# A later start for GpSimd's small loads in a two-block transformer kernel

## The chip, the cores and the metric

The kernel runs on one core of a Trainium2 chip. The metric is device time in microseconds: the median over several executions of the same program. A profiled execution gives the trace from which all rows below come; its times count from the first instruction of the span.

## The reference, cut to what matters

All is computed in float32 on one sequence of 256 tokens with a model width of 1024. Two layers of a first block (attention plus gated feed-forward) are followed by two layers of a second block. A layer of the second block is

```
x = x + 0.5 * swiglu(rmsnorm(x, ffn1_norm[l]), ffn1_wg[l], ffn1_wu[l], ffn1_wd[l])
h = rmsnorm(x, mix_norm[l]) @ w_in[l]
...   # three attention mixers on slices of h, with small weights:
...   # mla_w_uq, mla_w_ukv, mla_q_norm, mla_kv_norm, diff_lq/lk, diff_sub_norm, nsa_phi, nsa_pe
x = x + o @ w_out[l]
x = x + 0.5 * swiglu(rmsnorm(x, ffn2_norm[l]), ffn2_wg[l], ffn2_wu[l], ffn2_wd[l])

swiglu(x, wg, wu, wd) = (silu(x @ wg) * (x @ wu)) @ wd      # width 2816
```

So there are six feed-forward parts: one in each layer of the first block, and an opening one (ffn1) and a closing one (ffn2) in each layer of the second. The small weights of the attention block are first needed when the opening part is over.

## The kernel before, in words

Weights stream from memory in units of 1 MB. A feed-forward part has 42 units (FU). Most come through a ring of three buffers (raw, loaded on SyncE's DMA queue, L727). ScalarE rounds each unit to a high half (w_hi, L1016), VectorE makes the low half (w_lo, L1649), and TensorE multiplies activations with both (L2781 and L2785 for gate and up, L2657 to L2659 for down). Three products instead of one keep float32 accuracy.

The up and gate weights of six of the eleven column groups are not multiplied directly but "folded", two groups at a time: four quarters (fold_raw: LEFT, UPPER, LOWER, RIGHT, loaded at L732) are added by VectorE in four ways (L1816, L1823, L1832, L1840), and seven smaller products (L2870, L2871, L2874) replace eight. Of the places inside a part, units 0 to 3 are gate and up of groups 0 and 1, units 7 to 14 the first fold (with a down unit among them), unit 16 is up of group 5, unit 28 is up of group 8 (UP_AT[8]), units 31 to 38 the third fold, and 39 to 41 the last three units of the down-projection. At the start of a part SyncE issues several ring units and, as soon as their space is free, all four quarters of the first fold; later folds' quarters are issued as the earlier ones have been consumed.

Every unit that TensorE has finished adds one to the semaphore unit_used, counted over the whole program; lo_ready and hi_ready count the halves in the same way. Each engine runs its own list of instructions in program order and waits on such semaphores.

GpSimd's list is short. For each norm it turns a sum of squares into a reciprocal root (L844, L848). In each layer of the second block, right behind the power for the opening feed-forward part's norm, it waits for a condition and then issues ten transfers of attention weights (L969: uq, ukv, small, lamv) and six more (L978: phi1, phi2 and pe_rows for k and for v) on its own DMA queue, the software queue; in layer 0 two memsets follow. Next in its list is the power of the mixing norm, which needs the whole feed-forward part to be over. VectorE waits for the ten transfers in prepare (the lambda products, L2425), TensorE for the six in latents and for the ten in latent_queries.

The condition before is met at once: in layer 0 the rows of this part's norm have been prepared, in layer 1 the attention output of layer 0 has been turned. So the 16 transfers are issued while the part's first units run.

Of the kernel before, what the change touches and what calls it, by code (L numbers as in the profile page):

```python
# [46 lines left out]
UP_AT = {0: 1, 1: 3, 2: 6, 5: 16, 8: 28}  # L47
# [228 lines left out]
def build(nc, a, noted):  # L276

    with ExitStack() as ctx:
# [142 lines left out]
        ffns, second_units = [], []  # L421
# [79 lines left out]
        def sem(name):  # L501
            return ctx.enter_context(nc.semaphore(name))

        def sig(name):
            return Signal(name, sem(name), noted)
# [10 lines left out]
        hi_ready, lo_ready, unit_used = sem("hi_ready"), sem("lo_ready"), sem("unit_used")  # L516
# [23 lines left out]
        rows_ready, turned, turned_hi, turned_lo = (  # L540
            sig(n) for n in ("rows_ready", "turned", "turned_hi", "turned_lo"))
        proj_out, prep_ready, small_act = sig("proj_out"), sig("prep_ready"), sig("small_act")
# [147 lines left out]
        def _(sp):  # L690
# [46 lines left out]
            while u < TOTAL:  # L737
                if u not in starts:
                    load(u, units[u])
                    u += 1  # L740
                    continue
                (_, wg, wu, wd, _), f = starts[u]

                def load_gate(g):
# [84 lines left out]
        def _(pool):  # L829
            def zero(view, key):  # L830
                pool.memset(view, 0.0).then_inc(pool_order.sem, pool_order.mark(key))
# [8 lines left out]
            def power(scales, key, source=squares):  # L840

                pool.wait_ge(source.sem, source.at(key))
                for lo, hi, n in scales:
                    pool.tensor_scalar(sumsq[:, lo:hi], sumsq[:, lo:hi], 1.0 / n, EPS, ALU.mult,  # L844
                                       ALU.add).then_inc(pool_order.sem, pool_order.mark())
                pool.wait_ge(pool_order.sem, pool_order.n)
                lo, hi = scales[0][0], scales[-1][1]
                pool.tensor_tensor(rstd[:, lo:hi], sumsq[:, lo:hi], half[:, lo:hi], ALU.pow)\  # L848
                    .then_inc(rstd_ready.sem, rstd_ready.mark(key))
# [4 lines left out]
            def blocks(l, w):  # L854

                pool.wait_ge(heads_out_a.sem, heads_out_a.at((l, True, ("kc 1", "vc 1")[w])))
                if w == 0:
                    pool.wait_ge(prep_ready.sem, prep_ready.at(("pe_t", l)))
                else:
                    pool.wait_ge(heads_normed.sem, heads_normed.at(("window keys", l)))  # L860
                b4 = blk[w][:, :].rearrange("p (o g n) -> p g n o", o=16, g=B_G)
                for q in range(2):
                    rows_ = slice(HD * q, HD * (q + 1))
                    kc = kcv_t[:, SEQ * (2 * w + 1 - q):SEQ * (2 * w + 3 - q)].rearrange("p (g s) -> p g s", g=B_G)
                    for c in range(2):
                        seg = kc[rows_, :, 16 * c:16 * c + 240].rearrange("p g (n o l) -> p g n o l", o=8, l=2)
                        term = pe_t[rows_, 16 * w + 8 * c:16 * w + 8 * c + 8]
                        for g in range(B_G):
                            pool.tensor_tensor(
                                b4[rows_, g, :, 8 * c:8 * c + 8], seg[:, g, :, :, q],  # L870
                                term.unsqueeze(1).to_broadcast([HD, N_CMP, 8]), ALU.add)\
                                .then_inc(blocks_ready.sem, blocks_ready.mark((l, w)))

            def rotate_keys(l):

                pool.wait_ge(small_act.sem, small_act.at("angles"))
                pool.wait_ge(blocks_ready.sem, blocks_ready.at((l, 0)))
                pool.wait_ge(proj_out.sem, proj_out.at(("unit", second_units[l] + len(GROUP_OF2) - 1)))
                cos, sin = (w[:, :].rearrange("p (t f) -> p t f", t=NT)[:, :, 16:24].unsqueeze(2)
                            .to_broadcast([P, NT, B_G, 8]) for w in (cos2, sin2))  # L880

                def steps(i, col):
                    v = heads(proj[:, :, col:col + B_G * HD], B_G)
                    x1, x2 = v[:, :, :, 0:8], v[:, :, :, 8:16]
                    t1, t2 = (uq[:, o:o + 32].rearrange("p (t h f) -> p t h f", t=NT, h=B_G)
                              for o in (64 * i, 64 * i + 32))
                    return [(t1, x1, sin, ALU.mult), (t2, x2, sin, ALU.mult), (x1, x1, cos, ALU.mult),
                            (x1, x1, t2, ALU.subtract), (x2, x2, cos, ALU.mult), (x2, x2, t1, ALU.add)]
                for i, pair in enumerate(zip(steps(0, B_KS), steps(1, B_KW))):
                    for out, in0, in1, op in pair:  # L890
                        if i:
                            pool.wait_ge(heads_normed.sem, heads_normed.n - 1)
                        pool.tensor_tensor(out, in0, in1, op)\
                            .then_inc(heads_normed.sem, heads_normed.mark(("window keys", l)))
# [25 lines left out]
            def norm(j, source=squares):  # L920
                c = norm_column(j)
                power([(c, c + 2, D)], ("norm", j), source)
# [27 lines left out]
            for l in range(2):  # L950
                norm(9 + 3 * l)

                if l:
                    pool.wait_ge(turned_lo.sem, turned_lo.at(("o2", 0, 7)))
                else:
                    pool.wait_ge(prep_ready.sem, prep_ready.at(("rows", ("ffn1", 0), 3)))
                for dst, src in (
                    (uq[:, 0:576], a["mla_w_uq_2"][l, 0:P, :]),
                    (uq[0:HD, 576:1152], a["mla_w_uq_2"][l, P:A_QR, :]),
                    (ukv[:, :], a["mla_w_ukv_2"][l]),  # L960
                    (small[:, 0:A_QR], a["mla_q_norm_2"][l].partition_broadcast(P)),
                    (small[:, A_QR:A_QR + A_KVR], a["mla_kv_norm_2"][l].partition_broadcast(P)),
                    (small[:, A_QR + A_KVR:], a["diff_sub_norm_2"][l].partition_broadcast(P)),
                    (lamv[:, 0:32], a["diff_lq1_2"][l].partition_broadcast(P)),
                    (lamv[:, 32:64], a["diff_lk1_2"][l].partition_broadcast(P)),
                    (lamv[:, 64:96], a["diff_lq2_2"][l].partition_broadcast(P)),
                    (lamv[:, 96:128], a["diff_lk2_2"][l].partition_broadcast(P)),
                ):
                    pool.dma_start(dst, src).then_inc(layer_landed, 16)  # L969
                for w, which in enumerate("kv"):  # L970
                    for dst, src in (
                        (phi1[w][:, :].rearrange("p (o n) -> p o n", n=HD),
                         a[f"nsa_phi_{which}1_2"][l].rearrange("(o p) n -> p o n", p=P)),
                        (phi2[HD * w:HD * (w + 1), 0:HD], a[f"nsa_phi_{which}2_2"][l]),
                        (pe_rows[0:16, P * w:P * (w + 1)],
                         a[f"nsa_pe_{which}_2"][l].rearrange("(o l) d -> o (l d)", l=2)),
                    ):
                        pool.dma_start(dst, src).then_inc(phi_landed, 16)  # L978
                if l == 0:
                    for view in (k_cmp[:, :], v_cmp[:, :]):  # L980
                        zero(view, "zero2")
                norm(10 + 3 * l)
                power([(12, 14, A_QR), (14, 16, A_KVR)], ("latent", l))
                blocks(l, 0)
                rotate_keys(l)
                blocks(l, 1)
                for c in (6, 7):
                    power([(4 * c - 8, 4 * c - 4, HD)], ("sub", l, c), head_squares)
                norm(11 + 3 * l)
# [16 lines left out]
        def _(act):  # L1006
# [139 lines left out]

            def ffn(f):
                u0, _, _, _, last = ffns[f]
                base = NP * f

# [488 lines left out]
        def _(dve):  # L1639
# [87 lines left out]

            def ffn(f):
                u0, _, _, _, last = ffns[f]
                base, hidden_base = NP * f, NG * f  # L1730

# [1702 lines left out]
```

## Time and profile before

| | |
|---|---|
| median of three runs | 1578.75 us (1578.44 to 1578.83) |
| span of the profiled execution, first to last instruction | 1575.8 us |
| TensorE matmuls busy | 1548.6 us, 98% of the span |
| VectorE / ScalarE / GpSimd busy | 1331.5 / 989.4 / 93.4 us |
| mean granted TensorE clock | 0.998 of full speed |
| moved by the DMA engines | 270.84 MB, of it 7.09 MB on the software queue |

The profiled execution's own time was not recorded apart from its span; the runs shown lie about 2.95 us above that span. Busy time counts an engine's instructions, not its waits; a part of the program is slow where TensorE stands still or its clock is granted only in part.

### The profile page before, as it was taken

To read this page: it belongs to the slowest core of one execution; us is meant where nothing else is said; L and a number is where in the kernel's file an instruction comes from. 1 tells how busy PE (TensorE), PEld (TensorE's weight loads), DVE (VectorE), ACT (ScalarE), POOL (GpSimd) and SP (SyncE) were. 2 spreads that over 40 slices of the span, in tenths; PEclk is the share of its full clock that TensorE was granted. 3 is DMA by queue.
4 is the path that set the end of the run, shared out by engine and by line. 5 is a ranking of instruction groups with operands and counts; after the bars stand their busy time and mean duration, and the time that the engine had idled before them with its cause. 6 is when DMAs were issued, how large, how long until landed. Compare 5 with 4: busy or idle time off the path is not lost.

```text
span 1575.8 us, 21205 instructions
## 1 busy us (share of the span) xinstructions
PE 1548.6 (98%) x8276; PEld 1281.0 (81%) x8276; DVE 1331.5 (84%) x1438; ACT 989.4 (63%) x1382; POOL 93.4 (6%) x184
## 2 busy tenths in 40 slices
PE   9999999999999999999999999999999999999998
PEld 8778888877888887888877888888788877788886
DVE  6869999786999988999758599998899866789997
ACT  7756666675666665666558566665556556666564
POOL 1000000030000030000030000002000003000000
PEclk9999999999999999999999999999999999999999
DMA  8326663623665367563540365637555452074561
GB/s 292 133 81 241 240 214 108 203 83 130 241 240 190 107 194 249 211 239 112 183 134 2 110 241 211 230 118 237 194 213 213 134 186 81 2 240 162 212 214 54
DMA packets 150771, 270.84 MB, mean 172 GB/s; under 512 B 4968, under 2 KB 73824, under 8 KB 150672
## 3 DMA queue, kind: packets, MB, share of 16 engines
q1 hardware_dynamic: 147696, 261.87, 48.3%
q0 software_dynamic: 2544, 7.09, 1.7%
q8 instruction: 66, 1.08, 0.3%
q10 hardware_dynamic: 432, 0.53, 0.1%
q14 instruction: 33, 0.27, 0.1%
HBM read 268.42 MB, written 1.05 MB: 171 GB/s over the span
## 4 chain that ended last, share of the span: by engine, by line
PE 89%; DVE 5%; ACT 2%; DMA 2%; issue 1%; SPq 0%; POOL 0%; POOLq 0%; DVEq 0%; ACTq 0%
PE pair L2781 12%; PE bank L2657 8%; PE bank L2659 8%; PE bank L2658 8%; PE pair L2870 7%; PE pair L2874 7%; PE pair L2871 7%; PE pair L2785 6%; PE bank L2751 6%; PE bank L2724 3%; PE pair L3138 2%; DMA fold_raw<-in_ffn_wu 2%; PE bank L3189 1%; PE bank L3159 1%; PE pair L2657 1%
## 5 line engine op out<-in xcount | busy, mean ns | idle before, releaser
L1649 DVE TENSOR_TENSOR w_lo<-raw,w_hi 128x2048 fp32r<-128x2048 f32 (+2 forms) x185 | 419.5, 2276 | 61.4 <-ACT w_hi L1016 60.2
L1016 ACT ACTIVATE w_hi<-raw 128x2048 fp32r<-128x2048 f32 (+2 forms) x189 | 358.7, 1904 | 110.6 <-PE bank L2659 46.8
L1016 ACT ACTIVATE w_hi<-fold_raw 128x2048 fp32r<-128x2048 f32 x108 | 206.9, 1916 | 72.4 <-PE pair L2785 32.9
L1649 DVE TENSOR_TENSOR w_lo<-fold_raw,w_hi 128x2048 fp32r<-128x2048 f32 x108 | 246.0, 2288 | 1.5 <-ACT w_hi L1016 1.1
L2781 PE MATMUL pair<-xt,w_hi 128*128 128x512 f32 x912 | 221.7, 394 | 0.1
L2657 PE MATMUL bank<-w_hi,hid_hi 128*128 128x512 f32 x528 | 206.9, 392 | 1.5 <-DVE w_lo L1649 1.5
L2658 PE MATMUL bank<-w_hi,hid_lo 128*128 128x512 f32 x528 | 205.7, 390 | 0.0
L2659 PE MATMUL bank<-w_lo,hid_hi 128*128 128x512 f32 x528 | 205.6, 389 | 0.0
L2781 PEld LDWEIGHTS pair<-xt,w_hi 128*128 128x128 f32 x912 | 167.7, 188 | 33.3 <-issue 0.5
L2785 PEld LDWEIGHTS pair<-xt,w_lo 128*128 128x128 f32 x912 | 118.1, 191 | 5.2
L2785 PE MATMUL pair<-xt,w_lo 128*128 128x256 f32 x912 | 119.7, 283 | 0.0
L2657 PEld LDWEIGHTS bank<-w_hi,hid_hi 128*128 128x128 f32 x528 | 99.2, 188 | 22.7 <-DVE w_lo L1649 2.3
L2659 PEld LDWEIGHTS bank<-w_lo,hid_hi 128*128 128x128 f32 x528 | 99.1, 188 | 20.8
L2658 PEld LDWEIGHTS bank<-w_hi,hid_lo 128*128 128x128 f32 x528 | 99.3, 188 | 19.5
L2870 PE MATMUL pair<-w_hi,xs_hi 128*128 128x512 f32 x288 | 113.0, 392 | 0.0
L2871 PE MATMUL pair<-w_hi,xs_lo 128*128 128x512 f32 x288 | 112.5, 391 | 0.0
L2870 PE MATMUL pair<-w_hi,xt 128*128 128x512 f32 x216 | 85.1, 394 | 4.5 <-DVE gate_sum L1749 4.5
L2871 PE MATMUL pair<-w_hi,xt 128*128 128x512 f32 x216 | 85.1, 394 | 0.0
L2751 PE MATMUL bank<-w_hi,xt 128*128 128x512 f32 (+2 forms) x320 | 80.1, 372 | 1.3 <-DVE w_lo L1658 1.3
L844 POOL TENSOR_SCALAR sumsq<-sumsq 128x2 f32<-128x2 f32 (+3 forms) x31 | 7.2, 231 | 1223.4 <-ACT junk L1033 644.9
L2874 PE MATMUL pair<-w_lo,xs_hi 128*128 128x512 f32 x288 | 77.5, 391 | 0.0
L1368 ACT ACTIVATE probs<-pair,negmax 128x256 f32<-128x256 f32 (+1 forms) x168 | 72.8, 471 | 2.9 <-DVE negmax L2033 1.5
(355 smaller groups left out, 2627.0 us busy)
## 6 DMA issues: line engine op xcount, KB each, us to landing
raw<-in_ffn_wd SPq DMA_DIRECT2D x44, 1024.0 KB, 5.1
fold_raw<-in_w_gate_up SPq DMA_DIRECT2D x24, 1024.0 KB, 9.0
fold_raw<-in_ffn_wg SPq DMA_DIRECT2D x24, 1024.0 KB, 9.1
fold_raw<-in_ffn_wu SPq DMA_DIRECT2D x24, 1024.0 KB, 8.0
raw<-in_w_down SPq DMA_DIRECT2D x22, 1024.0 KB, 5.0
raw<-in_w_in SPq DMA_DIRECT2D x21, 1024.0 KB, 5.2
raw<-in_w_gate_up SPq DMA_DIRECT2D x20, 1024.0 KB, 5.1
raw<-in_ffn_wg SPq DMA_DIRECT2D x20, 1024.0 KB, 5.4
```

The costliest lines, as they stand in the source:

```text
L1016: act.activation(w_hi[u % RING][:, 0:filled(u)], raw_of(u)[:, 0:filled(u)], ACT.Copy)\
L1368: act.activation(probs[n % 3][:, 512 * u + lo:512 * u + lo + w], S_B[n % 2][:, 512 * u + lo:512 * u + lo + w], ACT.Exp, bias=negmax[:, c:c ...
L1649: dve.tensor_tensor(w_lo[s][:, 0:filled(u)], raw_of(u)[:, 0:filled(u)], w_hi[s][:, 0:filled(u)].bitcast(F32), ALU.subtract)\
L2657: pe.matmul(out, hi, w_h, start=first, stop=False)
L2658: pe.matmul(out, lo, w_h, start=False, stop=False)
L2659: return pe.matmul(out, hi, w_l, start=False, stop=last)
L2751: last = pe.matmul(second_bank(g, t), xt_chunk(t, x_part(xt, c)), w_part[s][:, w], start=(c == 0 and i == 0 and (n != 256 or t == 0)), sto ...
L2781: pe.matmul(out[:, 512 * m:512 * (m + 1)], w[0][:, c, P * m:P * (m + 1)], xt[:, 2 * SEQ * c:2 * SEQ * (c + 1)], start=(c == 0), stop=False)
L2785: return pe.matmul(out[:, 512 * m + SEQ:512 * (m + 1)], w[1][:, c, P * m:P * (m + 1)], hi_half(xt, c), start=False, stop=(c == KC - 1))
L2870: pe.matmul(out, hi[c], w, start=not more and c == 0, stop=False, skip_group_check=more)
L2871: pe.matmul(out, lo[c], w, start=False, stop=False, skip_group_check=more)
L2874: last = pe.matmul(out, hi[c], w_lo[s][:, 512 * c:512 * (c + 1)], start=False, stop=(c == 3), skip_group_check=more)
```

## The change

GpSimd's two start conditions are replaced by one: it waits until unit 28 of the opening feed-forward part has been used by TensorE, 28 being UP_AT[8] of 42 units. ffns[2 + 2 * l][0] is the number of that part's first unit. The 16 transfers, their order and everything else stay.

```
             for l in range(2):
                 norm(9 + 3 * l)
 
-                if l:
-                    pool.wait_ge(turned_lo.sem, turned_lo.at(("o2", 0, 7)))
-                else:
-                    pool.wait_ge(prep_ready.sem, prep_ready.at(("rows", ("ffn1", 0), 3)))
+                pool.wait_ge(unit_used, ffns[2 + 2 * l][0] + UP_AT[8] + 1)
                 for dst, src in (
                     (uq[:, 0:576], a["mla_w_uq_2"][l, 0:P, :]),
                     (uq[0:HD, 576:1152], a["mla_w_uq_2"][l, P:A_QR, :]),
```

## Rows read from the trace of the kernel before

**Rows 1.** Busy time by engine, from the page.

```profile
PE 1548.6 (98%) x8276; PEld 1281.0 (81%) x8276; DVE 1331.5 (84%) x1438; ACT 989.4 (63%) x1382; POOL 93.4 (6%) x184
```

**Rows 2.** The chain of waits in order of time: start us, us, what.

```profile
397.22 3.72 PE pair L2781 x16
...
462.07 3.64 PE pair L2781 x16
...
579.00 3.74 PE pair L2781 x16
...
649.72 3.64 PE pair L2781 x16
...
900.60 3.65 PE pair L2781 x16
...
965.57 3.64 PE pair L2781 x16
...
1078.98 3.65 PE pair L2781 x16
...
1148.01 3.64 PE pair L2781 x16
```

**Rows 3.** Waits from 565 to 630: who for whom, total us, times, longest.

```profile
ACT w_hi L1016 <- DMA raw<-in_ffn_wu: 3.6, 1, 3.6
...
PE pair L2870 <- DVE gate_sum L1749: 3.0, 1, 3.0
```

**Rows 4.** Stretches: us, busy by engine, granted clock, DMA share, GB/s.

```profile
702.00:723.00 21.00, 21.00 (x104) 17.80 (x104) 19.66 (x13) 12.09 (x10) 0.00 (x0) 1.00 0.30 102
590.00:600.00 10.00, 10.00 (x56) 8.66 (x55) 9.48 (x10) 4.84 (x4) 0.00 (x0) 1.00 1.08 286
610.00:620.00 10.00, 6.97 (x31) 5.74 (x31) 9.92 (x8) 4.72 (x4) 0.00 (x0) 0.83 0.58 228
915.00:925.00 10.00, 10.00 (x53) 8.61 (x52) 9.97 (x9) 6.28 (x5) 0.00 (x0) 1.00 1.05 392
```

**Rows 5.** DMA from 576 to 592: queues (share of 16 engines); issues, KB, us to landing.

```profile
q1 hardware_dynamic: 1307, 2.10, 37.6%
q0 software_dynamic: 457, 1.22, 37.1%
...
fold_raw<-in_ffn_wg SPq DMA_DIRECT2D x2, 1024.0 KB, 18.0
...
raw<-in_ffn_wu SPq DMA_DIRECT2D x1, 1024.0 KB, 16.1
...
pe_rows<-in_nsa_pe_v POOLq DMA_DIRECT2D x1, 8.0 KB, 10.9
```

**Rows 6.** DMA issues from 907 to 907.4, in a closing part: KB, us to landing.

```profile
raw<-in_ffn_wu SPq DMA_DIRECT2D x1, 1024.0 KB, 5.6
```

**Rows 7.** Timeline of GpSimd: start us, us, line, operation.

```profile
579.72 1.17 POOL L969 DMA_DIRECT2D uq<-in_mla_w_uq  x2
...
589.12 0.52 POOL L978 DMA_DIRECT2D pe_rows<-in_nsa_pe_v  x1
...
763.45 0.19 POOL L844 TENSOR_SCALAR sumsq<-sumsq 128x2 f32<-128x2 f32 x1 [173.49 <-ACT junk L1033]
```

**Rows 8.** Timeline around the new start: start us, us, engine, line, operation.

```profile
690.19 0.96 SPq L732 DMA_DIRECT2D fold_raw<-in_ffn_wg  x2
...
700.62 2.08 PE L2785 MATMUL pair<-xt,w_lo 128*128 128x256 f32 x16
...
718.10 0.37 SPq L727 DMA_DIRECT2D raw<-in_ffn_wd  x1
...
735.59 1.92 ACT L1016 ACTIVATE w_hi<-raw 128x2048 fp32r<-128x2048 f32 x1 [0.80 <-PE pair L2874]
...
767.54 0.18 DVE L2425 CUSTOM_DVE_ANT_0 junk<-lamv 128x32 f32<-128x32 f32 x1
```

**Rows 9.** DMA issues from 690.1 to 692: count, KB each, us to landing.

```profile
fold_raw<-in_ffn_wg SPq DMA_DIRECT2D x2, 1024.0 KB, 8.3
```

## The prediction

> **What bounds the kernel now.** I read the page's busy table first. TensorE's matmuls take 98% of the span [rows 1], so only time in which TensorE stands still, or runs at a lower clock, can be won or lost. A change on GpSimd, which does 93.4 us of work, counts only through what its transfers do to others. Next I read the chain of waits, to see whether the six feed-forward parts cost the same. They are the same 42 weight units by the same loops, so the same two marks can be compared in each: the product with unit 1 (up, group 0) and that with unit 16 (up, group 5). In a first-block part they stand 462.07 - 397.22 = 64.85 us apart; in a closing part of the second block 965.57 - 900.60 = 64.97, and the two other parts of these two kinds repeat that to within 0.3 us; but in the second block's two opening parts 649.72 - 579.00 = 70.72 and 1148.01 - 1078.98 = 69.03 [rows 2]. Those two are the only parts into which GpSimd's block of small loads falls.
>
> The waits of the first of them show how. ScalarE stood 3.6 us for a weight unit that had not landed, and TensorE then stood 3.0 us, in one piece, for what VectorE made out of late weights [rows 3]. The stretches show what was short: between 590 and 600 the DMA engines were fully busy (share 1.08) and moved 286 GB/s, while at the same place of a closing part they were as busy (1.05) and moved 392. Behind the pause the granted clock was 0.83 over 610 to 620, so part of that stretch ran at 1.2 instead of 2.4 GHz [rows 4]. The software queue holds 37.1% of the engines from 576 to 592, the weights' queue 37.6%; the same 1 MB unit takes 16.1 us to land there and 5.6 us in a closing part [rows 5, 6].
>
> **The change part by part.** It takes out the two start conditions and puts one wait in their place. Before, GpSimd issues 16 transfers per layer right after the norm's power: the first at 579.72, the last at 589.12 and 0.52 long, 9.92 us together [rows 7]. By the shapes in the code they write 2.2 MB. After, the same 16 go out when unit 28 of the same part has been used. No instruction is added or removed but a semaphore wait.
>
> *What goes.* The fold's four quarters and three ring units leave as one burst at the part's start, and no longer share the engines with these 2.2 MB. The cost of sharing is the excess between the two marks. As the undisturbed distance I take the mean of the two controls, (64.85 + 64.97) / 2 = 64.91 [rows 2]. The excess is 70.72 - 64.91 = 5.81 in layer 0 and 69.03 - 64.91 = 4.12 in layer 1, together 9.93 us. It holds the pauses and the slow-clock stretch behind the first of them. By 64.97 the sum is 9.81; with 0.3 us less than that in both layers it is 10.4. I exclude a larger gain, since nothing else in the part stands beside those transfers; a first-block part (64.85) has the same opening form as layer 0's and no excess, so the form costs nothing.
>
> *What comes.* In layer 0 the second half of unit 28's product begins at 700.62 and takes 2.08 us, so GpSimd is released at 702.7 [rows 8]. With the 9.92 us of issuing it is done at 712.6. The last transfer took 10.9 us from issue to landing in the crowded place [rows 5]; the same here gives 712.1 + 10.9 = 723.0. The DMA share from 702 to 723 is 0.30 [rows 4], where the start of the part has 1.08: the engines have room for 0.70 x 21 = 14.7 us of full work, and 2.2 MB at the 286 GB/s of the crowd are 7.7 us, an estimate.
>
> What shares this stretch are units of the down-projection. The last two quarters of the fold's third set are issued from 690.19 to 691.15 and take 8.3 us, so they have landed before the release [rows 8, 9]. The unit with the least room is issued at 718.10 and first read by ScalarE at 735.59, 17.5 us later [rows 8]. Bounds for its landing: 5.6 us undisturbed, 18.0 for the worst transfers of the crowd [rows 5, 6]. The first leaves 11.9 us to spare, the second is 0.5 us late, 1.0 in both layers. The crowd had four quarters and three ring units in flight and this place has one or two units, so the near end holds and I cost the new place at nothing. Its cover is that prefetch distance; without it each late microsecond would be one of TensorE's.
>
> *What waits for the small weights.* The first reader is VectorE's lambda product at 767.54 [rows 8], 44.5 us behind the landing at 723.0; TensorE's readers come later. Queued behind the new wait on GpSimd are only the same loads, two memsets in layer 0, and the power of the next norm, whose input comes at the end of the part, for 763.45 [rows 7]. Nobody waits for GpSimd in between. Cost nothing; it would cost something only if the release came over 40 us later. Layer 1 is the same loop, some 498 us on (unit 16 begins at 1148.01 there and at 649.72 here [rows 2]).
>
> The sum: 1578.75 - 9.93 = 1568.8 us. The profiled execution's span is 1575.8 and the runs have 1578.44 to 1578.83; some 2.95 us lie outside the span, which the change doesn't touch, so the span should become 1565.9.
>
> **The rivals.** *A, the forecast:* the whole excess returns and the new place is free: 1568.8, by the bounds of its terms 1568.4 to 1569.9; own range 1567.8 to 1570 with the scatter of the runs.
>
> *B, part of the excess stays.* The burst at the part's start fills the engines even without GpSimd (1.05 in a closing part [rows 4]), and the opening parts might need a little of what GpSimd leaves, the more so in layer 0, where GpSimd fetches a gain shortly ahead of the burst. For it: the margin is thin. Against it: the controls have the same burst and no excess. If half stays, 1578.75 - 5.0 = 1573.8.
>
> *C, the change doesn't do what it says.* If the count of used units were ahead of the plan, the wait would fall through and the loads stay where they are: 1578.75. Against it: ScalarE's and SyncE's own waits use the same count, and fold loads would then come before their space is free. The same time results if the excess came from something else in the opening parts than these loads.
>
> *D, the other side: the crowd moves with the loads to the down-projection units.* The weights' queue got 37.6% beside the software queue's 37.1% [rows 5], and that would be so again. Place: the unit issued at 718.10, and the one behind it. Price: it decides from 17.5 us of landing time; to end 0.2% (3.2 us) slower than before, the two layers must lose 9.9 + 3.2 = 13.1 us, 6.6 each, which means landing in 24 us. The worst of the crowd was 18.0. The Trainium skill, "DMA: Bandwidth & Descriptors", section "Queues, rings and completion order", has a rule for it: each DMA engine takes turns, packet by packet, between the queues that have work, so weights get half of an engine wherever GpSimd's packets pend. The equal shares agree. By that rule alone, a landing of 5.6 us becomes an estimate of 11.2, still 6 us early, and the sum stays 1568.8.
>
> **How the numbers follow.** A 0.82, B 0.08, C 0.05, D 0.05. The prediction is A's, 1568.8. A's own range carries about 8 in 10 by itself; since the margin of the burst is the least certain term, the range reaches some way into B: 1567.6 to 1571.6. The bound of what a measurement can tell is 0.2%, 3.2 us. A and B lie beyond it (faster 0.90), C within (0.05), D slower (0.05).
>
> **What would show it.** Unit 1 to unit 16 in the opening parts should measure 64.6 to 65.2 us, as in the controls; ScalarE's wait for a DMA there and TensorE's 3.0 us pause gone; the granted clock 1.00 throughout; a weight unit there landing in 5 to 6 us. GpSimd's block should begin about 118 us behind unit 1 (702.7 - 579.0 - 5.8), its last landing over 40 us ahead of the lambda product. From unit 28 to the part's end nothing should lengthen. The prediction is wrong if the excess of 4 to 6 us stands between the marks without GpSimd's transfers beside it (C), if some of it does (B), or if ScalarE waits for a DMA near down group 9 (D).

## The result, and the profile after

The changed kernel takes 1567.16 us (median of 4 executions, 1566.42 to 1567.89) against 1578.79 us for the kernel before (4 executions, 1578.44 to 1579.09): a ratio of 0.9929 with a 95% interval of 0.9915 to 0.9943. It is faster, as forecast, and by more: 11.6 us where 9.9 had been forecast, 0.4 us below the low end of the range.

The chain of waits after, in order of time (start us, us, what), with the marks of unit 1 and unit 16 in the two opening feed-forward parts that answer to [rows 2]. Line numbers are 3 lower than before behind the edit.

```profile
117.46 3.72 PE pair L2778 x16
...
578.04 3.74 PE pair L2778 x16
...
642.86 3.64 PE pair L2778 x16
...
1072.07 3.65 PE pair L2778 x16
...
1136.79 3.64 PE pair L2778 x16
```

The distances are 642.86 - 578.04 = 64.82 and 1136.79 - 1072.07 = 64.72, where there were 70.72 and 69.03. So 5.90 and 4.31 us went, 10.21 together. The first row is unit 1 of the first feed-forward part, long before anything that the change touches. Before, it stood at 118.40: the profiled execution after had run its opening 0.94 us faster. The span fell by 11.2 us, from 1575.8 to 1564.6, and 10.21 + 0.94 = 11.15 of that lies at these three places.

What VectorE's first sum waits for is the UPPER quarter of the fold. First the timeline of SyncE's queue and VectorE in the kernel before (start us, us, line, operation; in brackets the idle time ahead):

```profile
594.58 2.49 SPq L732 DMA_DIRECT2D fold_raw<-in_ffn_wu  x1
...
610.08 2.29 DVE L1816 TENSOR_TENSOR raw<-fold_raw,fold_raw 128x2048 f32<-128x2048 f32 x1 [3.35 <-issue]
```

and that issue among the DMA issues of the kernel before (the last number is us from issue to landing):

```profile
fold_raw<-in_ffn_wu SPq DMA_DIRECT2D x1, 1024.0 KB, 15.4
```

The same timeline after:

```profile
586.38 1.34 SPq L732 DMA_DIRECT2D fold_raw<-in_ffn_wu  x1
...
602.89 2.28 DVE L1813 TENSOR_TENSOR raw<-fold_raw,fold_raw 128x2048 f32<-128x2048 f32 x1
```

and the issue after:

```profile
fold_raw<-in_ffn_wu SPq DMA_DIRECT2D x1, 1024.0 KB, 13.5
```

Counted from unit 1, the quarter landed at 594.58 + 15.4 - 579.00 = 30.98 us before and lands at 586.38 + 13.5 - 578.04 = 21.84 us after. SyncE issues the four in the order LEFT, LOWER, UPPER, RIGHT; before, it came to UPPER 7.2 us later (15.58 against 8.34), held at the issues ahead of it. But the delay doesn't begin with the held issues. The ring unit just ahead of the quarters was issued at the same moment both times (585.76 before, 584.79 after, 6.8 us behind unit 1). Before, it took 16.1 us to land [rows 5], and after

```profile
raw<-in_ffn_wu SPq DMA_DIRECT2D x1, 1024.0 KB, 6.0
```

So it landed 22.9 us behind unit 1 before and 12.7 after, already 10 us apart, and UPPER landed 8 to 9 us behind it both times.

VectorE now reaches the sum 24.85 us behind unit 1 without idling, 3.0 us after the quarter is there; before, it sat idle and began 0.1 us after the landing, 6.2 us later than now. Behind that sum in VectorE's list is a gate sum on which TensorE waits: the 3.0 us pause of [rows 3], which is gone. ScalarE's wait of 3.6 us for a weight unit is gone too.

GpSimd's timeline after, which answers to [rows 7]:

```profile
696.13 1.17 POOL L966 DMA_DIRECT2D uq<-in_mla_w_uq  x2 [117.34 <-PE pair L2782]
```

The stretches after (busy us of PE, PEld, DVE, ACT, POOL, then granted clock, DMA share, GB/s), which answer to [rows 4]:

```profile
589.00:599.00 10.00, 10.00 (x56) 8.67 (x56) 9.97 (x10) 6.68 (x5) 0.00 (x0) 1.00 1.06 383
609.00:619.00 10.00, 10.00 (x54) 8.57 (x53) 10.00 (x7) 6.73 (x6) 0.00 (x0) 1.00 0.15 34
695.00:715.00 20.00, 20.00 (x100) 16.99 (x100) 18.66 (x12) 11.77 (x10) 10.23 (x18) 1.00 0.79 207
```

The block begins 696.13 - 578.04 = 118.1 us behind unit 1, released by the product of unit 28. The burst moves 383 GB/s instead of 286, the clock stays at 1.00 where it was 0.83, and TensorE is busy through all of the new stretch. The last small transfer is issued at 705.52 and lands 8.7 us later; the lambda product begins at 760.68.

One thing at the new place is not as forecast. SyncE issues a unit of the down-projection into GpSimd's block:

```profile
698.32 0.37 SPq L727 DMA_DIRECT2D raw<-in_ffn_wd  x1
```

and its issue among the DMA issues, after and then in e6 below, where GpSimd's block comes later and the same unit flies undisturbed:

```profile
raw<-in_ffn_wd SPq DMA_DIRECT2D x1, 1024.0 KB, 11.2
...
raw<-in_ffn_wd SPq DMA_DIRECT2D x1, 1024.0 KB, 4.8
```

So a single unit beside the block does take twice as long. Nobody waits, because ScalarE reads it only at 726.00, 27.7 us after its issue. The unit of which the prediction spoke is issued at 711.24, when the block's last transfers are about to land, and takes 5.2 us.

### The profile page after: what moved, and what is told of

Same layout as the page of the kernel before. It is cut to its first block, busy times and chain, and to the rows that moved or that the text cites. A ratio compares the mean times of both kernels' runs of the same rounds, so it can differ in the third digit from the quotient of the medians.

```text
span 1564.6 us, 21205 instructions
## 1 busy us (share of the span) xinstructions
PE 1543.8 (99%) x8276; PEld 1278.9 (82%) x8276; DVE 1330.9 (85%) x1438; ACT 989.4 (63%) x1382; POOL 93.4 (6%) x184
## 4 chain that ended last, share of the span: by engine, by line
PE 93%; DVE 4%; ACT 2%; issue 1%; DMA 0%; POOL 0%; SPq 0%; POOLq 0%; DVEq 0%; ACTq 0%
PE pair L2778 13%; PE bank L2654 8%; PE bank L2655 8%; PE bank L2656 8%; PE pair L2867 7%; PE pair L2868 7%; PE pair L2871 7%; PE pair L2782 7%; PE bank L2748 6%; PE bank L2721 3%; PE pair L3135 2%; PE bank L3186 1%; PE bank L3156 1%; PE pair L2654 1%; PE pair L2922 1%; PE pair L2655 1%
## 5 line engine op out<-in xcount | busy, mean ns | idle before, releaser
L2782 PEld LDWEIGHTS pair<-xt,w_lo 128*128 128x128 f32 x912 | 118.1, 191 | 5.2
L2748 PEld LDWEIGHTS bank<-w_hi,xt 128*128 128x128 f32 x320 | 55.9, 189 | 12.1 <-DVE w_lo L1655 2.2
```

Of the source, the lines that this page charges most:

```text
L2748: last = pe.matmul(second_bank(g, t), xt_chunk(t, x_part(xt, c)), w_part[s][:, w], start=(c == 0 and i == 0 and (n != 256 or t == 0)), sto ...
L2782: return pe.matmul(out[:, 512 * m + SEQ:512 * (m + 1)], w[1][:, c, P * m:P * (m + 1)], hi_half(xt, c), start=False, stop=(c == KC - 1))
```

## The experiments

In the table, "sum" is when VectorE's first fold sum begins behind unit 1 and "marks" the distance of unit 1 to unit 16, both in us, for layer 0 and layer 1. A ratio is to the kernel before on the same chip.

| kernel | time | ratio (95%) | sum | marks |
|---|---|---|---|---|
| before, as predicted from | 1578.79 | | 31.08, 29.39 | 70.72, 69.03 |
| after | 1567.16 | 0.9929 (0.9915 to 0.9943) | 24.85, 24.48 | 64.82, 64.72 |
| e1 before again | 1578.08 | 1.0000 (0.9991 to 1.0009) | 30.94, 28.74 | 70.57, 68.41 |
| e2 after again | 1567.44 | 0.9933 (0.9919 to 0.9946) | 24.86, 24.48 | 64.76, 64.72 |
| e3 layer 0 only | 1572.94 | 0.9966 (0.9954 to 0.9979) | 24.86, 29.97 | 64.78, 69.64 |
| e4 layer 1 only | 1573.32 | 0.9970 (0.9960 to 0.9979) | 32.26, 24.48 | 72.16, 64.70 |
| e5 from unit 4 | 1568.48 | 0.9938 (0.9923 to 0.9953) | 24.85, 24.48 | 64.80, 64.70 |
| e6 from unit 33 | 1567.84 | 0.9936 (0.9921 to 0.9951) | 24.85, 24.47 | 64.78, 64.66 |
| e7 from unit 40 | 1567.97 | 0.9939 (0.9923 to 0.9956) | 24.86, 24.48 | 64.75, 64.70 |
| e8 six moved | 1569.49 | 0.9947 (0.9932 to 0.9961) | 25.99, 24.48 | 65.65, 64.70 |
| e9 from unit 2 | 1577.49 | 0.9996 (0.9987 to 1.0006) | 31.74, 26.92 | 71.39, 68.02 |
| e10 from unit 1 | 1580.34 | 1.0014 (1.0005 to 1.0023) | 31.61, 31.49 | 71.29, 71.12 |
| e11 ten moved | 1568.43 | 0.9939 (0.9924 to 0.9954) | 25.45, 24.96 | 65.12, 64.70 |
| e12 UPPER second | 1572.25 | 0.9955 (0.9939 to 0.9972) | 28.58, 25.85 | 68.23, 66.39 |

**Both kernels again.** No edit.

> The kernel before, unchanged. Theory R (the gain between the marks is 10.2 us, and the rest of the 11.6 us between the medians is scatter of the program's opening from execution to execution): time within 1.5 us of 1578.8, unit 1 to unit 16 in the opening parts again 70.7 and 69.0 (each within 0.5), and the first-block mark of 118.40 may lie anywhere from 117.4 to 118.5. Rival S (the change itself makes the opening 0.94 us earlier): the mark lies at 118.4 within 0.1, as in the first trace.

> The changed kernel, unchanged. Theory R: 1567.2 within 1 us, marks 64.8 and 64.7 again, the first-block mark anywhere from 117.4 to 118.5. Rival S: that mark at 117.46 within 0.1 again.

Measured: 1578.08 (11 executions, 1577.08 to 1580.43) and 1567.44 (5 executions). Each time is 1.8 us above its span, in every execution of either kernel (1.76 to 1.89). The marks of the opening parts came as theory R has it, but for the 68.41 of e1, 0.1 us outside what R allowed. The first-block mark lies anywhere, in both runs above the 117.4 to 118.5 that R had allowed: 118.96 in e1, and in e2, the changed kernel, at

```profile
119.43 3.72 PE pair L2778 x16
```

that is, 2 us later than in the first profile of the same kernel. So the 0.94 us of the opening came from the execution and not from the change (S fell). The 19 executions of the kernel before that ran beside e1 to e4 reach from 1576.48 to 1580.70 with a median of 1578.28; the three that the prediction was given spanned 0.4 us.

**One layer at a time.**

```
                 if l:
                     pool.wait_ge(turned_lo.sem, turned_lo.at(("o2", 0, 7)))
                 else:
-                    pool.wait_ge(prep_ready.sem, prep_ready.at(("rows", ("ffn1", 0), 3)))
+                    pool.wait_ge(unit_used, ffns[2][0] + UP_AT[8] + 1)      # e3; e4 does the same for l == 1
```

> Only layer 0 waits for unit 28; layer 1 keeps its start. Theory R: 64.8 between the marks in layer 0, 69.0 in layer 1; faster than before by 5.9 us. Rival S: more than that by up to 0.9 us. Rival C (the excess does not come from these loads): 70.7 in layer 0 also here, no gain.

> Only layer 1 waits for unit 28. Theory R: 70.7 between the marks in layer 0 and 64.7 in layer 1; faster than before by 4.3 us, so that the gains of the two halves add up to 10.2. Rival C: 69.0 in layer 1 also here. A third way, in which the halves help each other: the two gains add up to 1 us or more below 10.2.

Measured against the 1578.28 beside them: 5.3 us faster and 5.0 us faster, 10.3 together, with 10.8 for both at once (e2). In each, the layer that was moved has its 64.7 to 64.8 and the other keeps its excess, so C fell. The times of the halves each lie within about 0.7 us of what was expected, which is inside the scatter. In e4 the layer that kept the old start shows how large the excess can be in another execution:

```profile
578.91 3.69 PE pair L2781 x16
...
651.07 3.64 PE pair L2781 x16
```

72.16 us, 1.4 more than in the trace on which the forecast rests.

**Other starts, later and earlier.** The new wait with another unit in place of UP_AT[8]:

```
-                pool.wait_ge(unit_used, ffns[2 + 2 * l][0] + UP_AT[8] + 1)
+                pool.wait_ge(unit_used, ffns[2 + 2 * l][0] + DOWN_AT[0] + 1)   # e5, unit 4
+                pool.wait_ge(unit_used, ffns[2 + 2 * l][0] + DOWN_AT[7] + 1)   # e6, unit 33
+                pool.wait_ge(unit_used, ffns[2 + 2 * l][0] + DOWN_AT[9] + 1)   # e7, unit 40
+                pool.wait_ge(unit_used, ffns[2 + 2 * l][0] + GATE_AT[1] + 1)   # e9, unit 2
+                pool.wait_ge(unit_used, ffns[2 + 2 * l][0] + UP_AT[0] + 1)     # e10, unit 1
```

> GpSimd's block starts when unit 4 of the opening part is used (some 22 us behind unit 1) instead of unit 28. Theory P (the excess is the overlap with the burst of first-fold quarters, which has landed some 26 us behind unit 1): only the burst's tail is touched, so unit 1 to unit 16 measures 64.7 to 66.0 in both layers and the time stays within 1567 to 1570. Rival Q (any place inside the first fold costs, since units 9 and 15 are in flight there): 67 us or more between the marks, time 1572 or more.

> The block starts when unit 33 is used, next to the issue of the down-projection's last two units, which have 17 to 20 us until they are read. Theory P (prefetch distance covers a landing of up to 18 us): same time as with unit 28, 1566.5 to 1568.5, no wait of ScalarE for a DMA near units 39 to 41. Rival D (the crowd moves to the down-projection): ScalarE waits there for raw<-in_ffn_wd, 1 us or more per layer, 1569 or more.

> The block starts when unit 40 is used, beside the loads of w_in, which are issued only some 8 us before they are read. Theory P (what counts is prefetch distance against a landing of 11 to 18 us): ScalarE waits for raw<-in_w_in, 3 to 8 us per layer, and the lambda product may wait for the small weights; 1573 to 1583. Rival (a late place is free as long as the small weights come in time): 1567 to 1569, as with unit 28.

Measured: 1568.48, 1567.84 and 1567.97, ratios that can't be told from that of unit 28, and no wait for a DMA in the stretches around the new starts. Units 4 and 33 came as theory P expected. In e5 the unit issued at 604.74, most of its time the only weight unit in flight, took 11.3 us instead of the 5.2 it takes after; ScalarE reads it at 633.48. Unit 40 did not come as expected: 6 to 16 us had been expected to be lost there and nothing was. GpSimd's first issue in e7 is at 744.70. The weight unit that SyncE issues just before, at 743.82, from issue to landing:

```profile
raw<-in_w_in SPq DMA_DIRECT2D x1, 1024.0 KB, 6.6
```

The DMA queues of e7 from 744 to 748, the weights' queue (packets, MB, share of 16 engines); the software queue has no packet there:

```profile
q1 hardware_dynamic: 735, 1.47, 101.0%
```

So this unit flew nearly alone: GpSimd's packets came only after 748, and it landed at 750.45. It took 6.6 us, against 5.1 for the median of the seven issued from 725 to 770, and ScalarE reads it 16 us after its issue. The next weight unit is issued at 757.73, when the block is nearly over. The units with only 8 us of distance, of which the expectation spoke, had landed before the block began. So the expectation failed because hardly any weight is in flight at that place, and not because a unit beside the block isn't slowed. What a unit with 8 us would lose there was not tried; by the 11.2 us above it would come some 3 us late, an estimate. The small weights land at 754.08 + 5.7 = 759.8, some 2 us ahead of the lambda product at 761.95.

> The block starts when unit 2 is used, 11.7 us behind unit 1, when SyncE has issued all four quarters of the first fold. The law read so far: excess = landing of the UPPER quarter behind unit 1, less 24.85 us. Theory I (the excess comes from SyncE's issues being held while GpSimd's packets pend; quarters already issued are hardly slowed): UPPER lands 22 to 24 us behind unit 1, 64.8 to 65.3 between the marks, time 1567 to 1569. Theory L (quarters already in flight share the engines and land later): UPPER lands at 27 us or later, 67 us or more between the marks, time 1571 or more.

> The block starts when unit 1 is used, 5.6 us behind its begin, just as SyncE comes to the quarters. Both I and L: excess as before or near it, 68 to 71 in layer 0, 67 to 70 in layer 1, time 1573 to 1579. If only what stands in the queues ahead of the burst counted (the block's first transfers beside ring units 5 and 6 of the part), 65 to 66 and 1567 to 1569.

Unit 2 tells the two forms of the mechanism apart. The issue of UPPER in layer 0 of e9, us to landing:

```profile
fold_raw<-in_ffn_wu SPq DMA_DIRECT2D x1, 1024.0 KB, 23.3
```

and the timeline of e9:

```profile
588.86 1.48 SPq L732 DMA_DIRECT2D fold_raw<-in_ffn_wu  x1
...
612.26 2.29 DVE L1813 TENSOR_TENSOR raw<-fold_raw,fold_raw 128x2048 f32<-128x2048 f32 x1 [6.82 <-issue]
```

SyncE issues UPPER 8.3 us behind unit 1 (580.52), as in the changed kernel, but the quarter then flies 23.3 us instead of 13.5 and VectorE sits 6.8 us idle. Theory I fell: quarters in flight are slowed just as well, and a held issue is only the form that the same shortage takes when GpSimd comes first. Starting 11 us later than the kernel before gained nothing (0.9996); starting 5 us later was worse than not moving at all (1.0014), by 2 us, and its marks and time lie a little above what was expected for unit 1. Two units further on, at unit 4, all is gained.

**Half of the bytes.** Six or ten of the 16 transfers, 1072 KB each way, wait for unit 28 and the others keep the old start:

```
                     pool.dma_start(dst, src).then_inc(layer_landed, 16)
+                pool.wait_ge(unit_used, ffns[2 + 2 * l][0] + UP_AT[8] + 1)
                 for w, which in enumerate("kv"):
...
```

(e8; in e11 the two loops are swapped, so that the phi loads come at the old start and the ten others behind the wait.)

> The first ten transfers (1.07 MB) keep the old start, the last six (1.07 MB) wait for unit 28. Theory P in its linear form (the burst has no slack, each byte costs its share): half the excess stays, 67.7 in layer 0 and 66.8 in layer 1, time 1572. With slack in the burst: less than half, 65 to 66.5 in both, time 1568 to 1570. Rival (issuing on GpSimd beside the burst costs, not the bytes; ten of sixteen issues remain): 68.5 and 67.3, time 1573.5.

> The six phi transfers keep the old start, the first ten wait for unit 28: the same 1.07 MB at each place as with the six moved, but other transfers. If bytes beside the burst count: as there, 65.6 in layer 0 and 64.7 in layer 1, time within 1568 to 1570.5. If the kind or number of the transfers counts (six issues against ten, 256-byte runs against broadcasts): a difference of 1 us or more in layer 0.

Measured: 65.65 and 65.12 in layer 0, 64.70 in layer 1 both times. Half the bytes leave less than a tenth of the excess between the marks, and in layer 1 nothing, where e8 had been expected to leave some. In layer 0 of e8 UPPER lands 25.9 us behind unit 1, 1.1 us past the moment at which VectorE gets to it. The burst has slack, about 3 us of VectorE's time, and half the bytes use it up. The kind of transfer matters little (0.5 us between e8 and e11).

**The quarter that is needed first.** The kernel before, with its old start, and one exchange in SyncE's list:

```
                 load_left(0)
-                load_lower(0)
                 load_upper(0)
+                load_lower(0)
                 load_right(0)
```

> The kernel before, GpSimd's loads at the old start, but SyncE issues the first fold's quarters in the order LEFT, UPPER, LOWER, RIGHT, so that UPPER, which VectorE's first sum needs, goes second instead of third. Law (excess = landing of the later of LEFT and UPPER behind unit 1, less 24.85 in layer 0 and 24.48 in layer 1): UPPER lands where LOWER did, 28.3 and 26.6 behind unit 1, so 68.2 and 66.8 between the marks instead of 70.7 and 69.0, time 1573 to 1575.5. Rival (all four quarters must be there, the whole burst's end counts): 70 to 71 and 68.5 to 69.5, 1577.5 to 1579.

Measured: 68.23 and 66.39, where the law had 68.2 and 66.8, and 1572.25 us, a little under the 1573 to 1575.5 expected. The issue of UPPER in layer 0 of e12, us to landing:

```profile
fold_raw<-in_ffn_wu SPq DMA_DIRECT2D x1, 1024.0 KB, 18.8
```

and the timeline of e12:

```profile
588.87 6.36 SPq L732 DMA_DIRECT2D fold_raw<-in_ffn_wu  x1
...
607.72 2.29 DVE L1816 TENSOR_TENSOR raw<-fold_raw,fold_raw 128x2048 f32<-128x2048 f32 x1 [0.63 <-issue]
```

The quarter lands at 588.87 + 18.8 - 579.14 = 28.5 us behind unit 1, and the sum follows at 28.58. GpSimd's loads still stand in the burst with all their bytes, and half of the excess is gone (3.45 and 1.69 us are left), because another quarter carries the delay. RIGHT, the last of the burst, lands 33.9 us behind unit 1 here and 33.7 in the kernel before. It is the landing of UPPER that TensorE pays for, not the end of the burst.

## Why the prediction was wrong

**The mechanism** held in its main steps. The excess came from these loads (C fell in e3 and e4), it came back whole (B fell: 64.82 and 64.72 against controls of 64.85 and 64.97), and the new place cost nothing (nobody waits for a DMA there; of rival D the crowding came true, 11.2 us for the unit issued at 698.32, and the price did not). By the table, the marks exceed 64.78 in layer 0 by what the sum is late: 31.08 - 24.85 = 6.23 gives 5.94, 32.26 - 24.85 = 7.41 gives 7.38, 25.99 - 24.85 = 1.14 gives 0.87, 28.58 - 24.85 = 3.73 gives 3.45. In layer 1 the loss over 64.70 is mostly 0.5 to 0.6 us less than the lateness over 24.48: 29.39 - 24.48 = 4.91 gives 4.33 in the kernel before. Two cases there lose more than the first sum is late: e9 (2.44 late, 3.32 lost) and e12 (1.37 late, 1.69 lost). In both VectorE idles a second time, 1.38 and 0.78 us at the sum that reads RIGHT, so that quarter counts as well once it is late enough.

Take from the span of each of the 14 traces its opening mark and what its two distances exceed 64.78 and 64.70: 1447.0 to 1447.2 us are left in every one, wherever the loads start. So all that differs between these executions lies in the opening and in these two places, and no other stretch pays for the move.

**The step that failed** is the sum, "1578.75 - 9.93 = 1568.8 us", with "some 2.95 us lie outside the span". The excess was read from one profiled execution and taken off the median of others. In every execution measured here, 1.8 us lie outside the span, so the profiled execution of the kernel before took 1575.8 + 1.8 = 1577.6 us, 1.15 us less than the median that I began from. From its own time the sum is 1577.6 - 9.93 = 1567.7, half a microsecond above the 1567.16 measured; with the 10.21 that the marks gave back it is 1567.4, which is what e2 measured. The sentence "I exclude a larger gain" was wrong as well: the excess itself varies by over 1 us a layer, and the gain between medians is 10.8 to 11.6. In the traces with the old start the distance in layer 0 was 70.57, 70.72 and 72.16, and in layer 1 68.41, 69.03 and 69.64. The profiled execution is the middle one of both, so the traces don't show whether the median execution loses more than it did. The smaller error is in the excess: 9.93 forecast, 10.21 measured, because the mean of the controls, 64.91, lies 0.1 to 0.2 us above what the opening parts reach.

**The range** took the scatter of three executions for that of the kernel. The opening's mark lay between 117.46 and 120.01 over 14 traces, whatever the kernel. How much of the first comparison's 11.6 us is due to that scatter and how much to a larger excess in its four executions of the kernel before can't be said, since they left no trace.

For rival D the Trainium skill's rule of turns ("DMA: Bandwidth & Descriptors", "Queues, rings and completion order") gave an estimate of 11.2 us for a weight unit beside GpSimd's block. The traces agree: 11.2 us for the unit issued at 698.32, against 4.8 in e6, and 11.3 against 5.2 for the unit of e5. In the burst UPPER's flight in e9 grew from 13.5 to 23.3, a little less than double. The prediction had taken 5.6 us instead, because only one or two units share the new place. That reason failed; the cost of nothing came out by the prefetch distance alone, which is 27.7 us for the unit that was slowed.

No version that I ran beats the changed kernel: wherever the loads miss the burst, the marks are 64.7 to 64.8 and nothing is left to gain from their place.

## What to carry to other kernels

A small load off the critical path costs where it meets a burst that someone waits for, and what it costs is the lateness of the one transfer that is needed first, past that consumer's slack. At the four places tried from unit 4 to unit 40 the same bytes were free, even where they doubled a unit's flight, because that unit was read only 16 us or more after it had landed. Compare the same two marks in all repetitions of a stage, those with the suspect beside them and those without: the difference is the price. Take a sum off the time of the execution from which it was read, and ask how that execution stands to the median before giving a range of 0.1%.

## What the runs showed of the hardware that I had not expected

SyncE's issues themselves grew long while GpSimd's packets pended: UPPER's issue took 2.49 us before and 1.34 after, and the two quarters ahead of it 8.36 together against 1.13. The unit ahead of them, whose issue took 0.37 us both times, was as late as they were. One megabyte beside GpSimd's block was slowed by 6.4 us (4.8 to 11.2), and a quarter in the burst by 10 us (13.5 to 23.3). And executions differ by some 2.5 us in their first 120 us, those of the changed kernel alone by 2 us.
